# Taking the attention output's PSUM bank from the ring of four side banks

**Trace summary.** How to read it: one execution, slowest core, us unless ns; L and a number is a source line. 1 busy time by engine, 2 the same in 40 slices (tenths; PEclk the granted TensorE clock), 3 DMA queues, 4 the chain that set the end, 5 groups by cost and what they waited for, 6 DMA issues and landing times.

```text
span 2124.6 us, 33206 instructions
## 1 busy us (share of the span) xinstructions
PE 1923.1 (91%) x14316; PEld 1633.6 (77%) x14316; DVE 977.0 (46%) x1769; ACT 649.6 (31%) x1210; POOL 181.3 (9%) x170
## 2 busy tenths in 40 slices
PE   5987899949998999989889999997988869999997
PEld 4755788836665666658779999997866769999996
DVE  4744424352332232236884322357666574423355
ACT  5333323120110010016443222234455543222232
POOL 0012000000000000000210000004122320000012
PEclk9998999968999999999989999998999979999998
DMA  4211233548999999972112232233201224232342
GB/s 155 77 53 50 92 119 139 208 164 342 425 426 428 425 426 426 428 325 101 56 45 80 85 105 80 90 119 117 96 29 59 100 90 139 90 110 80 100 139 80
DMA packets 58087, 355.78 MB, mean 167 GB/s; under 512 B 6304, under 2 KB 8992, under 8 KB 45648
## 3 DMA queue, kind: packets, MB, share of 16 engines
q1 hardware_dynamic: 53968, 340.02, 41.8%
q0 software_dynamic: 3504, 12.73, 1.7%
q10 hardware_dynamic: 464, 0.85, 0.1%
HBM read 349.38 MB, written 4.19 MB: 166 GB/s over the span
## 4 chain that ended last, share of the span: by engine, by line
PE 70%; DVE 12%; DMA 9%; ACT 5%; issue 2%; POOL 1%; SPq 0%; DVEq 0%; ACTq 0%; POOLq 0%
PE bank L426 49%; DMA e<-in_we 8%; PE bank L611 7%; PE bank L633 4%; PE bank L472 1%; DVE wlo L1110 1%; ACT SS L2451 1%; PE bank L644 1%; PE bank L760 1%; PE bank L645 1%; DVE scr L1272 1%; DVE ztmp L1716 1%; POOL zacc L2556 1%; DVE SS L1856 1%; DVE sm L1863 1%
## 5 line engine op out<-in xcount | busy, mean ns | idle before, releaser
L426 PE MATMUL bank<-nhi,whi 128*128 128x256 f32 (+2 forms) x1472 | 424.5, 288 | 3.4 <-DVE nlo L1726 1.9
L426 PE MATMUL bank<-nhi,wlo 128*128 128x256 f32 (+2 forms) x1472 | 420.3, 286 | 0.0
L426 PE MATMUL bank<-nlo,whi 128*128 128x256 f32 (+2 forms) x1472 | 420.0, 285 | 0.0
L1110 DVE TENSOR_TENSOR wlo<-raw,whi 128x1024 fp32r<-128x1024 f32 x243 | 303.0, 1254 | 138.8 <-ACT whi L1970 135.1
L1970 ACT CAST whi<-raw 128x1024 fp32r<-128x1024 f32 x247 | 256.6, 1043 | 126.1 <-PE bank L426 103.8
L426 PEld LDWEIGHTS bank<-nhi,whi 128*128 128x128 f32 x1472 | 279.7, 190 | 8.5 <-DVE nlo L1726 2.5
L426 PEld LDWEIGHTS bank<-nhi,wlo 128*128 128x128 f32 x1472 | 279.0, 190 | 1.5
L426 PEld LDWEIGHTS bank<-nlo,whi 128*128 128x128 f32 x1472 | 279.4, 190 | 0.9
L611 PE MATMUL bank<-e,xT 128*64 128x256 f32 x2048 | 237.5, 385 | 1.0 <-DVE xT L1401 1.0
L611 PEld LDWEIGHTS bank<-e,xT 128*64 128x64 f32 x2048 | 143.4, 138 | 82.9 <-issue 17.7
L426 PE MATMUL bank<-ghi,whi 128*128 128x256 f32 (+1 forms) x704 | 200.8, 285 | 0.0
(11 more groups left out here) (330 smaller groups left out, 2966.6 us busy)
## 6 DMA issues: line engine op xcount, KB each, us to landing
e<-in_we SPq DMA_DIRECT2D x96, 2048.0 KB, 34.8
raw<-in_w_down SPq DMA_DIRECT2D x64, 512.0 KB, 3.3
raw<-in_w_gate SPq DMA_DIRECT2D x48, 512.0 KB, 3.2
raw<-in_w_up SPq DMA_DIRECT2D x48, 512.0 KB, 3.3
raw<-in_w_q SPq DMA_DIRECT2D x12, 512.0 KB, 4.2
B<-in_rel POOLq DMA_DIRECT2D x8, 512.0 KB, 3.9
raw<-in_w_gc SPq DMA_DIRECT2D x8, 512.0 KB, 3.9
raw<-in_w_ga SPq DMA_DIRECT2D x8, 512.0 KB, 4.3
```

Of the source, the lines that this page charges most:

```text
L426: i = e.matmul(o, a, x[:, k0 + k, c0:c1], start=(k == 0 and n == 0), stop=(k == j.K - 1 and n == 2))
L1110: e.tensor_tensor(wlo[wslot(u)][:], raw[u % NRAW][:], whi[wslot(u)][:].bitcast(F32), ALU.subtract).then_inc(*hit("dve_low", ("lo", u)))
```

**Old kernel.**

- median of 3 runs: 2126.19 us (2123.14 to 2126.44)
- profiled execution, its own time: 2126.44 us
- span of the profile: 2124.6 us
- TensorE matmul busy: 1923.1 us (91%)
- VectorE busy: 977.0 us (46%)
- ScalarE busy: 649.6 us (31%)
- GpSimd busy: 181.3 us (9%)
- granted TensorE clock, mean: 0.95
- second attention, first scores to last output: 1538.5 to 1658 us

**Reference program.**

```python
def sliding_window_attention(h, k_blk, v_blk, w_q, b_q, w_o, b_o, sinks, bias, valid):
    q = (h @ w_q + b_q)                       # 16 query heads of 64, 2 key-value heads
    ...
    logits = jnp.einsum('bnqhgd,bnshd->bhgnqs', q, k_blk) * (HEAD_DIM ** -0.5)
    logits = logits + bias                    # own block of 128 keys and the one before
    logits = jnp.where(valid, logits, -jnp.inf)
    m = jnp.maximum(logits.max(axis=-1, keepdims=True), sink)
    p = jnp.exp(logits - m)
    denom = p.sum(axis=-1, keepdims=True) + jnp.exp(sink - m)
    probs = p / denom
    o = jnp.einsum('bhgnqs,bnshd->bnqhgd', probs, v_blk)
    return o @ w_o + b_o
```

**Patch.** The bank of a unit's output is no longer taken from banks 2 and 3 but from banks 4 to 7, in turn with the turned probabilities and the scores. No instruction's size, data or engine changes, and no other line does.

```diff
@@ def pe_attention2():
                 yield
                 if i >= 2:
                     g, t = (i - 2) // 4, (i - 2) % 4
-                    b = take(("o2", i - 2), O2)
+                    b = take(("o2", i - 2), SIDE)
                     for x in range(2):
                         w.wait_ge(*at("v2", t + x))
                     for hp in range(2):
```

**Forecast.** The prediction took VectorE and ScalarE to set the second attention's step: 10 x 1.3 = 13 us, perhaps 1 to 2 us for the clock, against a 3.3 us wait that may go; taken as +14 us, 2140 us, range 2131 to 2150.

**Effect.** Change in run time: +0.63%.

The changed kernel takes 2138.46 us (median of 5 runs, 2133.69 to 2140.99), against 2125.96 us for the kernel before (5 runs, 2119.43 to 2126.44). The ratio is 1.0063, 95% interval 1.0041 to 1.0085: slower, by 12.5 us between the medians.

What follows compares the result with a forecast made beforehand.

Steps and rivals of the forecast that it cites:

- What bounds the attention: Second attention: VectorE and ScalarE, not TensorE, set a step; scores are written about 2.1 us ahead of VectorE's end.
- The cost of a step, 1.2 to 1.4 us: Second attention: scores (1.13 us) come to lie between VectorE's subtraction and the softmax, adding 1.2 to 1.4 us a step.
- Ten such steps, 13 us: Unit 3 and the second to fourth unit of each later group of four: 10 x 1.3 = 13 us.
- The boundaries between groups of four units: First unit of a group: waits for its queries anyway, 2.9 us at most, behind that subtraction; not among the ten.
- Its rival: Group boundaries absorb the delay, only the 3.3 us wait is felt, near 2123 us; within 0.2% 0.07, faster 0.05.
- The clock, 1 to 2 us at group boundaries: TensorE's waits gather into longer pauses; the lowered clock after them may cost 1 to 2 us at some group boundaries.
- A saving of 3.3 us from an output that no longer waits for its bank: Second attention: one wait of an output for a bank, 3.3 us, may go, counted against the cost.

**Why the prediction was right in sum, and wrong in three of its terms.**

The main cause: five PSUM banks a step are now taken from a ring of four, so a unit's scores (a unit is four heads by 128 queries) fall on the bank that held the output of the unit three before. TensorE has to wait with them until VectorE has made its last read of that output, a subtraction. VectorE makes that read directly ahead of the softmax that needs those scores, so about 1.1 us of matmuls, whose result in a steady step used to lie ready some 1 us before VectorE came to it, come to lie on the chain between two VectorE operations. With that order forced on the kernel before, by one added wait and with its banks left as they were, it took 2137.7 us, ratio 1.0067 (1.0051 to 1.0084) to the kernel before timed beside it (2123.1 us): as slow as the change (1.0063). With the banks shared, but in a ring of six, where no score falls on an output's bank, it took 2121.9 us, ratio 0.9997 (0.9987 to 1.0007). The order costs; the sharing does not.

The Trainium skill, page "Perfetto Trace Analysis", section "Matmuls", advises that independent groups of matmuls rotate through different banks, so that ScalarE's and VectorE's emptying of one overlaps the matmuls of the next. The runs here agree: with five banks taken a step from a ring of four the overlap was lost for the scores, and the softmax waited 16.5 us for them (4.9 us in the kernel before); from a ring of six it waited 3.7 us.

Point by point:

- *What bounds the attention.* The prediction took the chain through VectorE and ScalarE as the limit, with scores ready ahead of it. Right: VectorE's added wait for scores, 16.5 - 4.9 = 11.6 us, nearly equals the 12.8 us by which the attention stretch grew, while TensorE's busy time did not change (1923.1 and 1922.9 us). Two details were misread, and the sum uses neither. The scores lay ready 1.39 us ahead of VectorE's end at 1584.17, not 2.1: TensorE ended them at 1581.65 + 1.13 = 1582.78. And the two subtractions 5.85 us apart read the outputs of successive units, which lay in two banks.
- *The cost of a step, 1.2 to 1.4 us.* Right for a steady step at full clock: the distance from the subtraction's start to the softmax's grew from 0.31 to 1.71 us, 1.40 us.
- *Ten such steps, 13 us.* Wrong in the count. With TensorE's pauses filled, at full clock, seven of them cost 1.0 to 1.4 us and three 0.02 to 0.15 us, 9.6 us together. In two of the three the softmax had been waiting 1.17 us for late scores in the kernel before already; in the third VectorE had a weight split of 2.83 us in that place. The prediction read the cost off a steady step and did not look at what already stood in each of the ten places.
- *The boundaries between groups of four units.* The prediction gave the first unit of a group no cost, since it waits for its queries anyway. Right in sum: the three steps into a new group changed by +0.5, -0.4 and -0.2 us. Its rival, that the boundaries and the work there absorb the delay and the time ends near 2123 us, did not come: they took nothing back of the 12.5 us in the ten steps. Nor did the end of the attention hide any of it to speak of: from the last unit's softmax to the first sum that reads the projected output it took 25.5 us, 25.8 before.
- *The clock, 1 to 2 us at group boundaries.* Too small, and in the wrong place. In the steps within a group the lowered clock cost 2.9 us: after a pause of 2.44 us the granted clock was 0.50 from 1614 to 1620 us, and in such stretches scores took 2.08 us instead of 1.13 or came late behind slower transposes. With extra products filling the pauses these 2.9 us went from the steps, and the kernel took 2130.4 us, ratio 1.0036 (1.0021 to 1.0050). That interval overlaps the change's (1.0041 to 1.0085), so the 2.9 us stand on the steps of one profiled execution each; how much it is in other executions is not shown. At two boundaries the lowered clock even went away: TensorE waits 1.2 us there for the queries instead of 2.5, and the clock behind it is 1.00 instead of 0.50. The Trainium skill, page "TensorE: Matmul & The Clock Gate", section "What's actually happening", says that the throttled clock is the default and that activity releases it; the filled pauses agree, with scores at 1.13 to 1.14 us in all ten steps.
- *A saving of 3.3 us from an output that no longer waits for its bank.* Wrong in its reading: there was no such wait. The weight-load row of the pause ahead of that output names a subtraction of VectorE, but the output's bank had been free since 1643.3 us, and the pause began at about 1649; the subtraction named is another unit's. The matmul row of the same pause names ScalarE's copies of the probabilities, 2.86 us before and 2.39 us after, and in the ring of six the copies alone are named, with 2.73 us. So 2.8 us of the wait stayed. The prediction counted this as a possibility only, so it cost its sum little.

The forecast of +14 us met a measured +12.5 in part by luck, because errors cancel: the sum had 3.4 us too much for the ten steps (13 against 9.6, nearly all of it for the three that cost next to nothing) and 1 to 2 us too little for the clock (1 to 2 against 2.9). What remains of the attention's 12.8 us after 9.6 for the order and 2.9 for the clock, 0.3 us, lies at the boundaries between groups and in the head and tail of the stretch.

**What to carry to other kernels.**

When a ring of buffers serves several uses in a fixed pattern, count back as many takes as the ring has places: that use is what each new one will wait for. If its last reader sits directly ahead of the consumer in the fixed order of one engine, the producer's duration lands on the chain between the two; here a ring of six instead of four was enough to avoid it. When pricing such a wait, look at every place where it falls, since some already hold another wait or other work, and add the clock that TensorE loses when its pauses gather into one. Before counting on a gain from a wait, check in the program which read frees that buffer: the name in a row of waits can be that of a later operation of the same engine.

**What the runs showed that was not expected.**

Pauses of TensorE that are almost alike went with different clocks. In the changed kernel the granted clock fell to 0.50 behind pauses of 2.44 and 2.45 us ahead of scores, and stayed at 1.00 behind one of 2.32 us and behind those of 1.20 to 1.49 us. In the kernel before with the one wait added it fell behind pauses of 1.92, 2.23 and 2.36 us and stayed at 1.00 behind one of 2.38 us. So the length of the pause alone does not tell, and what does stays open. With one or two extra products in each pause the whole stretch from 1580 to 1660 us was granted 1.00. The other surprise is what cost nothing: scores, outputs and transposed probabilities rotated through the same six banks with no measurable loss (ratio 0.9997).
